# A later place for the token list of the next expert pass

## The chip, the cores and the metric

The kernel runs on one core of one Trainium2 chip. The metric is the device time of one execution in microseconds (us), as the median of several runs. TensorE multiplies matrices, ScalarE and VectorE work on elements, GpSimd does small sums and issues the indexed transfers, SyncE issues the plain ones.

## The reference

One decoder layer and a final RMSNorm, for 512 tokens of width 1024. Attention and retention come first, then a mixture of experts, which is most of the time: each token goes to 4 of 32 experts.

```python
logits = (x2d @ w_router) + b_router
top_val, top_idx = lax.top_k(logits, TOP_K)          # 4 of 32
gates = softmax(top_val)
# the (token, expert) pairs are sorted by expert and cut into blocks of 128
h = xb @ w_in[e] + b_in[e]                            # 128x1024 @ 1024x2048
glu = minimum(h[:, ::2], 7.0)
lin = clip(h[:, 1::2], -7.0, 7.0)
act = glu * sigmoid(1.702 * glu) * (lin + 1.0)
y = act @ w_out[e] + b_out[e]                         # 128x1024 @ 1024x1024
# y * gate is summed over a token's four experts and added to x
```

All is float32.

## The kernel before, in words

The mixture runs in passes. A pass is one expert and up to 128 of its tokens. With these inputs there are 33: pass 0 is written out, passes 1 to 32 are the loop over `one_pass`, and what is left of the last pass follows behind the loop.

**Chunks.** A pass takes twelve chunks of weights of 1 MB (128 x 2048 floats). Chunks 0 to 3 are the first half of the up projection, 4 to 7 the down projection of the pass before, 8 to 11 the second half of the up projection. SyncE loads them into a ring of six slots, and a load waits until the slot's last chunk has been split. ScalarE rounds a chunk to its high part (`make_hi`), VectorE subtracts this from the chunk, which gives the low part (`make_lo`, here called a split, line 1435). Three buffers hold each kind of part. TensorE multiplies with them (`product`, lines 801, 803 and 809): eight matmuls with the high part, then four with the low part (809), and this frees the buffer.

**The tokens of the next pass.** While pass p runs, the tokens of pass p + 1 are found and fetched, over four engines:

1. GpSimd, `prepare_list(p + 1)`: `slot_from`, the place of each token in the pass (line 1618).
2. VectorE, `slots_one_hot(p + 1)`: a one-hot matrix of `slot_from` (line 1419).
3. TensorE, `token_list(p + 1)`: four matmuls of this matrix with the route table, 4 columns wide, into bank 6 (line 768).
4. VectorE, `read_list(p + 1)`: three small copies out of the bank, of which the last is `token_next` (lines 1427 to 1430).
5. GpSimd, `gather(p + 1)`: an indexed transfer of 128 rows of 4 KB, 512 KB in all, to `x_rows` (line 1632).
6. TensorE, `x_transposes(p + 1, 0)` and `(p + 1, 1)`: eight transposes of these rows, ahead of chunk 10 and chunk 11 of pass p (line 776). The first waits for `idx_ready` and `gathered`.
7. ScalarE and VectorE make the high and low parts of x (`x_hi`, `x_lo`) at the beginning of pass p + 1.

Each engine works through a queue whose order is written out by hand in its own `one_pass`. On GpSimd the order is `prepare_list(p + 1)`, `gather(p + 1)`, `scatter(p - 1)` (an indexed store of finished rows, line 1639, behind ScalarE's `scale_rows`), `pick(p + 1)`, a wait until the scatter has landed, and `keep_lists`. So the next `prepare_list` stands behind the landing of a scatter.

On VectorE stand beside the splits: `swiglu(p - 1, 1)` and `swiglu(p, 0)`, three instructions each (lines 1447, 1448, 1451), and `act_lo`, the low part of the transposed activations (line 1456).

Of the kernel before, what the change touches and what calls it, by code (L numbers as in the profile page):

```python
# [107 lines left out]
def build(nc, x, positions, norm1_g, w_in, lambda_q1, lambda_k1, lambda_q2, lambda_k2, diff_norm_g,  # L108
# [3 lines left out]
    with ctx:  # L112
# [9 lines left out]
        def wait(eng, semaphore, value):  # L122

            if not (isinstance(value, int) and value <= 0):
                eng.wait_ge(semaphore, value)
# [307 lines left out]
        def by_pass(eng, body):  # L433

            with eng.Fori(1, MAX_PASSES) as p:
                with eng.If(p < passes[eng]):
                    body(p)
# [101 lines left out]
        def _(pe):  # L539
# [224 lines left out]
            def token_list(p):  # L764

                pe.wait_ge(onehot_ready, p + 1)
                for i in range(NT):
                    mm = pe.matmul(bank[6][:, 0:4], onehot[:, i, :], route_cur[:, i, :],  # L768
                                   start=(i == 0), stop=(i == NT - 1))
                mm.then_inc(list_ready, 1)  # L770

            def x_transposes(p, a):
                if a == 0:
                    pe.wait_ge(gathered, 16 * (p + 1))
                for k in range(KH):
                    mm = pe.transpose(bank[6 + a][:, k * P:(k + 1) * P],  # L776
                                      x_rows[:, (a * KH + k) * P:(a * KH + k + 1) * P], ident)
                mm.then_inc(x_transposed, 1)
# [16 lines left out]
            def product(p, j, dst, k0, left_hi, left_lo, start, stop):  # L795
                c = Step(p, j)
                pe.wait_ge(hi_made, c.number + 1)
                for k in range(2):
                    for f in range(2):
                        cols = slice(f * 512, (f + 1) * 512)  # L800
                        pe.matmul(dst[:, f, :], left_hi[:, k0 + k, :], hi[c.buffer][:, k, cols],  # L801
                                  start=(start and k == 0), stop=False)
                        pe.matmul(dst[:, f, :], left_lo[:, k0 + k, :], hi[c.buffer][:, k, cols],  # L803
                                  start=False, stop=False)
                pe.wait_ge(lo_made, c.number + 1)
                for k in range(2):
                    for f in range(2):
                        cols = slice(f * 512, (f + 1) * 512)
                        mm = pe.matmul(dst[:, f, :], left_hi[:, k0 + k, :], lo[c.buffer][:, k, cols],  # L809
                                       start=False, stop=(stop and k == 1))  # L810
                mm.then_inc(chunk_used, 1)

            def bias_of_half(g):
                for f in range(2):
                    at_f = (2 * g + f) * 512
                    pe.matmul(pair[g][:, f, :], pick_bias, b_in_parts[:, at_f:at_f + 512], start=True, stop=False)

            def up(p, g, k):
                product(p, g * SECOND + k, pair[g], 2 * k, xT_hi, xT_lo, False, k == QUARTERS - 1)

            def down(p, j, k):
                product(p, j, pair[2], 2 * k, actT_hi, actT_lo, k == 0, k == QUARTERS - 1)

            def act_transposes(p, g):
                pe.wait_ge(act_ready, p * 2 + (g + 1))
                for n in range(4):
                    mm = pe.transpose(bank[7][:, n * P:(n + 1) * P], act_rows[:, g, n * P:(n + 1) * P], ident)  # L827
                mm.then_inc(act_transposed, 1)

            def first_half(p, before):  # L830
                pe.wait_ge(pick_ready, p + 1)
                if before:
                    pe.wait_ge(half_read, p * 2 - 1)
                bias_of_half(0)
                pe.wait_ge(xT_lo_made, p * 2 + 1)
                up(p, 0, 0)
                up(p, 0, 1)
                token_list(p + 1)
                pe.wait_ge(xT_lo_made, p * 2 + 2)
                up(p, 0, 2)  # L840
                if before:
                    act_transposes(p - 1, 1)
                up(p, 0, 3)

            def second_half(p, before):
                if before:
                    pe.wait_ge(half_read, p * 2)
                bias_of_half(1)
                up(p, 1, 0)
                act_transposes(p, 0)  # L850
                up(p, 1, 1)
                pe.wait_ge(idx_ready, p + 2)
                x_transposes(p + 1, 0)
                up(p, 1, 2)
                pe.wait_ge(actT_lo_made, p * 2 + 1)
                x_transposes(p + 1, 1)
                up(p, 1, 3)

            def one_pass(p):
                first_half(p, True)  # L860
                pe.wait_ge(down_banks_free, p)
                pe.wait_ge(actT_lo_made, p * 2 - 1)
                down(p, DOWN, 0)
                down(p, DOWN + 1, 1)
                pe.wait_ge(actT_lo_made, p * 2)
                down(p, DOWN + 2, 2)
                down(p, DOWN + 3, 3)
                second_half(p, True)

            first_half(0, False)  # L870
            second_half(0, False)
            by_pass(pe, one_pass)
            done = after_last(pe)
# [243 lines left out]
        def _(dve):  # L1117
# [123 lines left out]
            for i in range(NT):  # L1241
# [6 lines left out]
                if i >= 1:  # L1248

                    j = i - 1  # L1250
# [165 lines left out]
            def slots_one_hot(p):  # L1416
                wait(dve, list_ready, p)
                dve.wait_ge(route_ready, p + 1)
                dve.tensor_tensor(onehot, slot_id.unsqueeze(1).to_broadcast([P, NT, SLOTS]),  # L1419
                                  slot_from[:, :].unsqueeze(2).to_broadcast([P, NT, SLOTS]), ALU.is_equal)\  # L1420
                    .then_inc(onehot_ready, 1)

            def read_list(p):
                dve.wait_ge(list_ready, p + 1)
                wait(dve, gathered, 16 * p)
                wait(dve, lists_kept, p)
                chain(dve.tensor_scalar(list_next[:, 0:1], bank[6][:, 0:1], NOWHERE, None, ALU.add))
                chain(dve.tensor_reduce(list_next[:, 1:2], bank[6][:, 2:4], AX_X, ALU.add))
                chain.settle()
                dve.tensor_copy(token_next[:, :], bank[6][:, 1:2]).then_inc(idx_ready, 1)  # L1430

            def make_lo(p, j):
                c = Step(p, j)
                dve.wait_ge(hi_made, c.number + 1)
                dve.tensor_tensor(lo[c.buffer], raw[c.slot], hi[c.buffer].bitcast(F32), ALU.subtract).then_inc(lo_made, 1)  # L1435
# [7 lines left out]
            def swiglu(p, g):  # L1443
                glu, shifted = (pair[g].rearrange("p b (c a) -> p a b c", a=2)[:, a] for a in range(2))
                gate, line, result = (m.rearrange("p (b c) -> p b c", b=2) for m in (sig, lin, act_rows[:, g, :]))
                dve.wait_ge(sig_ready, p * 2 + (g + 1))
                chain(dve.tensor_scalar(line, shifted, LIMIT + 1.0, 1.0 - LIMIT, ALU.min, ALU.max))
                dve.scalar_tensor_tensor(gate, glu, LIMIT, gate, ALU.min, ALU.mult).then_inc(half_read, 1)
                chain.settle()
                dve.wait_ge(half_read, p * 2 + (g + 1))  # L1450
                dve.scalar_tensor_tensor(result, gate, ACT_LIMIT, line, ALU.min, ALU.mult).then_inc(act_ready, 1)
# [7 lines left out]
            def one_pass(p):  # L1459
                x_lo(p, 0)  # L1460
                make_lo(p, 0)
                make_lo(p, 1)
                x_lo(p, 1)
                make_lo(p, 2)
                slots_one_hot(p + 1)
                swiglu(p - 1, 1)
                make_lo(p, 3)
                read_list(p + 1)
                make_lo(p, 4)
                make_lo(p, 5)  # L1470
                act_lo(p - 1, 1)
                make_lo(p, 6)
                swiglu(p, 0)
                for j in range(7, 11):
                    make_lo(p, j)
                act_lo(p, 0)
                make_lo(p, 11)
# [14 lines left out]
            load_pass_count(dve)  # L1492
            x_lo(0, 0)
            make_lo(0, 0)
            slots_one_hot(1)
            make_lo(0, 1)
            x_lo(0, 1)
            make_lo(0, 2)
            make_lo(0, 3)
            read_list(1)  # L1500
            make_lo(0, 8)
            make_lo(0, 9)
            swiglu(0, 0)
            make_lo(0, 10)
            act_lo(0, 0)
            make_lo(0, 11)
# [203 lines left out]
```

## Time and profile before

| | |
|---|---|
| median of 3 runs | 1662.37 us (1658.98 to 1664.15) |
| the profiled execution, its own time | 1664.15 us |
| its span, first to last instruction | 1662.4 us |
| TensorE busy in the span | 1536.2 us, 92% |
| VectorE busy | 1321.1 us, 79% |
| ScalarE busy | 1006.7 us, 61% |
| GpSimd busy | 312.0 us, 19% |
| mean granted clock of TensorE | 0.955 |
| passes of the loop | about 420 to 1600 us |

The profile is one execution, and all times in it count from its first instruction. A row of the timeline has the start, the length, the engine, the line of the kernel, the operation, its tiles (written<-read), its count, and in brackets how long the engine was idle before and what ended it. Names of tiles are the program's: `split` are the buffers of high and low parts, `ring` the raw chunks, `pair` the accumulators, `operands` the transposed x, the activations and the one-hot, `work` the general space in which `x_rows` lies. The granted clock is 1.00 at full rate.

### The profile page before, as it was taken

What the parts mean: (1) busy time and instruction counts of PE and PEld (TensorE: products, weight loads), DVE (VectorE), ACT (ScalarE), POOL (GpSimd) and SP (SyncE); (2) the same over time, 40 slices, a digit from 0 to 9 for tenths busy, and PEclk for the clock granted to TensorE, in tenths of its full rate; (3) what the DMA queues carried; (4) which work ended last, traced back from release to release, by engine and by line L of the source; (5) the groups of instructions that cost most, each with busy time, mean ns of one, the idle gap of its engine ahead of it and who ended that gap; (6) DMA issues with size and microseconds to landing.
All of it is one profiled execution on the core that took longest, in us unless ns stands there. A gap on an engine that the chain in (4) does not pass through costs nothing.

```text
span 1662.4 us, 23889 instructions
## 1 busy us (share of the span) xinstructions
PE 1536.2 (92%) x7535; PEld 1252.7 (75%) x7535; DVE 1321.1 (79%) x1260; ACT 1006.7 (61%) x897; POOL 312.0 (19%) x376
## 2 busy tenths in 40 slices
PE   3999777978999999999999999999999999999982
PEld 2999556756878877777777777778777777787761
DVE  4543562358989999989989999989899999899886
ACT  5221451225777777777777777777767777777752
POOL 0000312002121211221221221222222111212212
PEclk8999796977999999999999999999999999999996
DMA  8210601015999999999999999999999999999984
GB/s 258 87 42 1 253 1 32 26 38 197 360 353 358 348 353 356 367 364 358 365 367 341 357 355 359 371 351 366 358 370 337 356 355 369 358 356 368 362 311 180
DMA packets 141837, 476.45 MB, mean 287 GB/s; under 512 B 12785, under 2 KB 29809, under 8 KB 141745
## 3 DMA queue, kind: packets, MB, share of 16 engines
q1 hardware_dynamic: 128096, 445.23, 71.8%
q0 software_dynamic: 10128, 28.06, 5.2%
q10 hardware_dynamic: 3584, 2.78, 0.5%
q8 instruction: 18, 0.29, 0.1%
q14 instruction: 11, 0.08, 0.0%
HBM read 463.45 MB, written 21.50 MB: 292 GB/s over the span
## 4 chain that ended last, share of the span: by engine, by line
PE 55%; DMA 19%; issue 13%; DVE 4%; ACT 4%; POOL 2%; POOLq 2%; SPq 0%; ACTq 0%; DVEq 0%
DMA expert_rows<-work,dest_cur 17%; PE pair L801 12%; PE pair L809 12%; PE pair L803 12%; PE pair L693 4%; PE pair L560 3%; PE pair L564 3%; PE pair L559 3%; ACT work L1062 2%; DVE operands L1419 1%; DMA ring<-in_w_in 1%; PE pair L768 1%; POOLq L1607 1%; PE pair L827 1%; PE pair L738 1%
## 5 line engine op out<-in xcount | busy, mean ns | idle before, releaser
L1435 DVE TENSOR_TENSOR split<-ring,split 128x2048 fp32r<-128x2048 f32 x396 | 895.2, 2287 | 79.8 <-ACT split L1036 78.6
L1036 ACT CAST split<-ring 128x2048 fp32r<-128x2048 f32 x396 | 757.3, 1913 | 246.5 <-PE pair L809 241.8
L801 PE MATMUL pair<-split,operands 128*128 128x512 f32 x1584 | 642.4, 406 | 7.7 <-issue 7.7
L803 PE MATMUL pair<-split,operands 128*128 128x512 f32 x1584 | 626.8, 396 | 0.0
L809 PE MATMUL pair<-split,operands 128*128 128x512 f32 x1584 | 434.2, 395 | 0.0
L801 PEld LDWEIGHTS pair<-split,operands 128*128 128x128 f32 x1584 | 298.9, 189 | 72.7 <-issue 8.1
L809 PEld LDWEIGHTS pair<-split,operands 128*128 128x128 f32 x1584 | 297.9, 188 | 73.3
L803 PEld LDWEIGHTS pair<-split,operands 128*128 128x128 f32 x1584 | 299.2, 189 | 64.8
L1639 POOL DMA_INDIRECT expert_rows<-work,dest_cur x33 | 58.9, 1784 | 477.3 <-PE pair L809 454.6
L1632 POOL DMA_INDIRECT work<-h_rows,token_next x34 | 76.7, 2256 | 234.5 <-DVE token_next L1430 229.4
L559 PE MATMUL pair<-split,operands 128*128 128x256 f32 x384 | 95.9, 283 | 9.4 <-issue 9.4
L560 PE MATMUL pair<-split,operands 128*128 128x256 f32 x384 | 95.8, 288 | 0.0
L1042 ACT CAST operands<-pair 128x512 fp32r<-128x512 f32 x66 | 38.8, 587 | 89.9 <-PE pair L776 47.6
L559 PEld LDWEIGHTS pair<-split,operands 128*128 128x128 f32 x384 | 73.8, 192 | 9.6 <-issue 9.6
L1645 POOL CAST dest_cur<-list_mid 128x1 int32<-128x1 f32 x33 | 32.5, 985 | 232.7 <-DMA expert_rows<-work,dest_cur 232.7
L1196 DVE COPY work<-pair 128x256 f32<-128x256 f32 x24 | 10.2, 424 | 80.4 <-PE pair L564 80.4
L1613 POOL COPY first_cur<-work 128x1 f32 (+1 forms) x34 | 66.5, 1957 | 39.7 <-issue 31.2
L560 PEld LDWEIGHTS pair<-split,operands 128*128 128x128 f32 x384 | 73.4, 191 | 0.0
L693 PE MATMUL pair<-late_ring,work 128*128 128x256 f32 x256 | 59.6, 396 | 4.6 <-issue 2.9
L693 PEld LDWEIGHTS pair<-late_ring,work 128*128 128x128 f32 x256 | 50.8, 200 | 13.2 <-issue 3.7
L1056 ACT CAST operands<-pair 128x512 fp32r<-128x512 f32 x66 | 38.3, 581 | 34.7 <-PE pair L827 34.7
L935 ACT COPY work<-pair 128x256 f32<-128x256 f32 x24 | 8.9, 372 | 82.6 <-PE pair L564 82.6
(210 smaller groups left out, 1305.4 us busy)
## 6 DMA issues: line engine op xcount, KB each, us to landing
ring<-in_w_moe_in SPq DMA_DIRECT2D x264, 1024.0 KB, 8.8
ring<-in_w_moe_out SPq DMA_DIRECT2D x132, 1024.0 KB, 8.4
ring<-in_w_in SPq DMA_DIRECT2D x12, 1024.0 KB, 10.4
ring<-expert_rows SPq DMA_DIRECT2D x3, 2048.0 KB, 8.0
late_ring<-in_w_o SPq DMA_DIRECT2D x4, 1024.0 KB, 9.4
resid<-in_x SPq DMA_DIRECT2D x4, 512.0 KB, 6.2
h_rows<-work ACTq DMA_DIRECT2D x4, 512.0 KB, 2.7
late_ring<-expert_rows SPq DMA_DIRECT2D x4, 512.0 KB, 5.6
```

What stands on the lines that cost most here:

```text
L559: pe.matmul(dst, hT_hi[:, k, at_i], w_hi[s][:, k, :], start=(k == 0), stop=False)
L560: pe.matmul(dst, hT_lo[:, k, at_i], w_hi[s][:, k, :], start=False, stop=False)
L564: mm = pe.matmul(dst, hT_hi[:, k, at_i], w_lo[s][:, k, :], start=False, stop=(k == KT - 1))
L693: mm = pe.matmul(dst, mixT[:, i % 2, k, :], slot(s)[:, k, :], start=(k == 0), stop=(k == KT - 1))
L801: pe.matmul(dst[:, f, :], left_hi[:, k0 + k, :], hi[c.buffer][:, k, cols], start=(start and k == 0), stop=False)
L803: pe.matmul(dst[:, f, :], left_lo[:, k0 + k, :], hi[c.buffer][:, k, cols], start=False, stop=False)
L809: mm = pe.matmul(dst[:, f, :], left_hi[:, k0 + k, :], lo[c.buffer][:, k, cols], start=False, stop=(stop and k == 1))
L1036: act.copy(hi[c.buffer], raw[c.slot]).then_inc(hi_made, 1)
L1435: dve.tensor_tensor(lo[c.buffer], raw[c.slot], hi[c.buffer].bitcast(F32), ALU.subtract).then_inc(lo_made, 1)
L1613: chain(pool.tensor_copy(first_cur[:, :], col(pass_first, p)))
L1632: pool.indirect_dma_start(out=x_rows, out_offset=None, in_=h2_dram, in_offset=bass.IndirectOffsetOnAxis(ap=token_next[:, 0:1], axis=0))\
L1639: pool.indirect_dma_start(out=y_dram, in_=y_rows, in_offset=None, out_offset=bass.IndirectOffsetOnAxis(ap=dest_cur[:, 0:1], axis=0), bound ...
```

## The change

Three hand-written orders are edited; no instruction is added or dropped.

- TensorE: `token_list(p + 1)` moves from between up chunks 1 and 2 to behind the first down chunk (chunk 4). In pass 0 it moves to behind the first half.
- VectorE: `slots_one_hot(p + 1)` moves from behind split 2 to behind split 4, and `read_list(p + 1)` from behind split 3 to behind split 7. In pass 0 the one-hot moves to behind split 2, and the reading to behind `swiglu(0, 0)`.

```diff
@@ TensorE, first_half
                 up(p, 0, 0)
                 up(p, 0, 1)
-                token_list(p + 1)
                 pe.wait_ge(xT_lo_made, p * 2 + 2)
                 up(p, 0, 2)
@@ TensorE, one_pass
                 down(p, DOWN, 0)
+                token_list(p + 1)
                 down(p, DOWN + 1, 1)
@@ TensorE, pass 0
             first_half(0, False)
+            token_list(1)
             second_half(0, False)
@@ VectorE, one_pass
                 make_lo(p, 2)
-                slots_one_hot(p + 1)
                 swiglu(p - 1, 1)
                 make_lo(p, 3)
-                read_list(p + 1)
                 make_lo(p, 4)
+                slots_one_hot(p + 1)
                 make_lo(p, 5)
                 act_lo(p - 1, 1)
                 make_lo(p, 6)
                 swiglu(p, 0)
-                for j in range(7, 11):
+                make_lo(p, 7)
+                read_list(p + 1)
+                for j in range(8, 11):
                     make_lo(p, j)
@@ VectorE, pass 0
             make_lo(0, 0)
-            slots_one_hot(1)
             make_lo(0, 1)
             x_lo(0, 1)
             make_lo(0, 2)
+            slots_one_hot(1)
             make_lo(0, 3)
-            read_list(1)
             make_lo(0, 8)
             make_lo(0, 9)
             swiglu(0, 0)
+            read_list(1)
             make_lo(0, 10)
```

## Rows read from the trace of the kernel before

**Rows 1.** The page's chain that ended last, by line.

```profile
DMA expert_rows<-work,dest_cur 17%; PE pair L801 12%; PE pair L809 12%; PE pair L803 12%; PE pair L693 4%; PE pair L560 3%; PE pair L564 3%; PE pair L559 3%; ACT work L1062 2%; DVE operands L1419 1%; DMA ring<-in_w_in 1%; PE pair L768 1%; POOLq L1607 1%; PE pair L827 1%; PE pair L738 1%
```

**Rows 2.** One stretch: length, busy by engine, granted clock, DMA share, GB/s.

```profile
902.00:940.00 38.00, 37.71 (x173) 30.30 (x172) 34.68 (x27) 27.61 (x21) 8.49 (x11) 1.00 0.97 359
```

**Rows 3.** TensorE's waits in 420 to 1600: us, times, longest.

```profile
PE pair L768 <- DVE operands L1419: 8.7, 30, 0.3
```

**Rows 4.** Timeline of TensorE over one pass.

```profile
895.16 0.60 PE L776 MATMUL pair<-cst,work 128*128 128x128 f32 x4
...
906.77 1.10 PE L809 MATMUL pair<-split,operands 128*128 128x512 f32 x4
...
908.95 0.40 PE L803 MATMUL pair<-split,operands 128*128 128x512 f32 x1
...
925.03 1.09 PE L809 MATMUL pair<-split,operands 128*128 128x512 f32 x4
...
932.46 0.60 PE L776 MATMUL pair<-cst,work 128*128 128x128 f32 x4
```

**Rows 5.** Timeline of TensorE in pass 0.

```profile
397.52 1.09 PE L809 MATMUL pair<-split,operands 128*128 128x512 f32 x4
...
399.13 0.39 PE L803 MATMUL pair<-split,operands 128*128 128x512 f32 x1
...
411.53 0.60 PE L776 MATMUL pair<-cst,work 128*128 128x128 f32 x4
```

**Rows 6.** Timeline of GpSimd: gathers (L1632), slot_from (L1618), a scatter (L1639).

```profile
428.93 2.26 POOL L1632 DMA_INDIRECT work<-h_rows,token_next  x1 [17.50 <-DVE token_next L1430]
...
907.08 0.29 POOL L1618 TENSOR_SCALAR slot_from<-pos_cur,first_cur 128x4 f32<-128x4 f32 x1 [0.21 <-POOL pos_cur L1615]
913.50 2.30 POOL L1632 DMA_INDIRECT work<-h_rows,token_next  x1 [6.12 <-DVE token_next L1430]
929.99 1.57 POOL L1639 DMA_INDIRECT expert_rows<-work,dest_cur  x1 [14.18 <-PE pair L809]
...
1584.67 2.30 POOL L1632 DMA_INDIRECT work<-h_rows,token_next  x1 [6.13 <-DVE token_next L1430]
```

**Rows 7.** Timeline of VectorE: end of pass 0's swiglu, then one pass.

```profile
407.49 0.69 DVE L1451 SCALAR_TENSOR_TENSOR work<-work 128x512 f32<-128x512 f32 x1
...
904.28 2.29 DVE L1435 TENSOR_TENSOR split<-ring,split 128x2048 fp32r<-128x2048 f32 x1 [0.83 <-ACT split L1036]
907.41 0.69 DVE L1419 TENSOR_TENSOR operands<-work,slot_from 128x512 fp32r<-128x512 f32 x1 [0.84 <-POOL slot_from L1618]
908.02 0.68 DVE L1447 TENSOR_SCALAR work<-pair 128x512 f32<-128x512 f32 x1
...
910.01 2.28 DVE L1435 TENSOR_TENSOR split<-ring,split 128x2048 fp32r<-128x2048 f32 x1
...
912.57 4.49 DVE L1435 TENSOR_TENSOR split<-ring,split 128x2048 fp32r<-128x2048 f32 x2
916.98 0.68 DVE L1456 TENSOR_TENSOR operands<-pair,operands 128x512 fp32r<-128x512 f32 x1
...
921.77 8.89 DVE L1435 TENSOR_TENSOR split<-ring,split 128x2048 fp32r<-128x2048 f32 x4
```

**Rows 8.** The gathers' line and the scatters': from issue to landing.

```profile
L1632 POOL DMA_INDIRECT work<-h_rows,token_next x34: 1072/2288/2320, 380.0 to 1584.7; - x34
...
DMA to landing us min/median/max: 4.4/10.8/11.4
...
L1639 POOL DMA_INDIRECT expert_rows<-work,dest_cur x33: 1309/1585/8722, 445.8 to 1633.3; - x33
...
DMA to landing us min/median/max: 7.5/9.1/10.9
```

**Rows 9.** Issues of transfers in 420 to 1600: the gathers' median us to landing.

```profile
work<-h_rows,token_next POOLq DMA_INDIRECT x32, 10.8
```

**Rows 10.** Stretches ahead of the passes: length, TensorE busy, granted clock, DMA, GB/s.

```profile
214.00:217.00 3.00, 1.29 (x9) 1.00 0.01 3
218.00:221.00 3.00, 3.00 (x14) 0.50 0.00 0
237.00:241.00 4.00, 1.86 (x22) 1.00 0.00 0
```

## The prediction

> **What bounds the kernel now.** I read the page first, then the busy times of one stretch, the waits, and one pass instruction by instruction. The page's chain [rows 1] puts 17% of the span on the scatter of expert rows, which invites the thought that the scatter is the bound. The table of a stretch says otherwise [rows 2]: in 38 us TensorE is busy 37.71, VectorE 34.68, ScalarE 27.61, at full clock. The passes are bound by TensorE. The chain runs over the scatter only because slot_from stands behind it on GpSimd, and the one-hot behind slot_from, and the one small wait that TensorE has in a pass is for the one-hot: 30 passes, 0.29 us each [rows 3].
>
> The gathers, one per pass, run from 428.93 to 1584.67 us, 31 periods [rows 6]: a pass takes 37.28 us. The loop has 32 of them [rows 9], behind pass 0.
>
> **What the old place costs.** From the last block of matmuls of up chunk 1 to the second matmul of up chunk 2, over the list and its wait, it takes 2.18 us (906.77 to 908.95) [rows 4]. In pass 0 the list doesn't wait, and the same stretch takes 1.61 us (397.52 to 399.13) [rows 5]. So the wait costs 0.57 us, more than the 0.29 that is booked as idle. What is late is slot_from: GpSimd's sum starts at 907.08 [rows 6], VectorE's one-hot at 907.41, after 0.84 us of idle [rows 7].
>
> **The change, part by part.** *The list matmuls, behind the first down chunk.* Four matmuls are moved, none added. The one-hot is made two splits and a swiglu later, while slot_from comes where it did, and nothing waits. 0.57 us in 30 passes: -17 us. VectorE loses its 0.84 us too, which TensorE doesn't feel.
>
> *VectorE's order.* Would TensorE now wait for a low part? I laid the new order out for the pass whose first x transposes were at T = 895.16 [rows 4]. The split of chunk 2 starts at 904.28, T + 9.12 [rows 7]. Steps from start to start in the same rows: a split 2.22 us (8.89 for four), a swiglu 1.99 (908.02 to 910.01), the one-hot 0.61 (907.41 to 908.02), the low part of the activations the same (0.68 busy against 0.69), the reading of the list 0.34 (910.01 to 912.57, less a split). Behind split 2 come swiglu, splits 3 and 4, one-hot, split 5, low part, split 6, swiglu, split 7: it ends at T + 9.12 + 13.32 + 3.98 + 0.61 + 0.61 = T + 27.6. TensorE's matmuls with that low part were at 925.03 [rows 4], less 0.57 T + 29.3. In the trace split 7, the first of the four at 921.77, ended at T + 28.8. So the reordering costs nothing; TensorE's own work covers it by 1.7 us.
>
> *The reading of the list, and what hangs on it.* This part decides. It now stands behind split 7, not split 3. It is done, and the next split starts, at T + 28.0, where it was 912.57, T + 17.4. GpSimd starts the gather 0.93 us after that point (913.50) [rows 6, 7]: at T + 28.9. TensorE wants the rows for its next x transposes. Those came at 932.46, T + 37.3 [rows 4], and the gather had landed at about T + 29.1; that is 8 us of cover. Without the wait for the one-hot TensorE comes at T + 36.7. So the gather has 7.8 us to be hidden in, and the gathers take 10.8 us from issue to landing at the median, 4.4 to 11.4 [rows 8].
>
> I take 10.8, because the surroundings are alike: today the gather starts 1.2 us behind the end of split 3, which frees a ring slot for SyncE's next load, with splits following; in the new order the same is true of split 7, and the stream of weights (359 GB/s [rows 2]) goes on. The 4.4 us is the one gather that runs before that stream starts. The landing is at T + 39.7, with 0.1 for TensorE to start T + 39.8: it waits 3.0 us in each pass. The high parts, splits and next list all start from these transposes, so the wait is not caught up. It is the period: 39.8 us against 37.28, +2.5 in 32 passes, **+80 us** (the 17 us are inside this). Bounds from rows: 4.4 us, hidden, and 11.4, 0.6 more per pass, +19 us. The scatter's 7.5 to 10.9, median 9.1 [rows 8], lies between.
>
> *What is queued behind the moved wait.* On GpSimd the gather stands ahead of the previous pass's scatter, which started at 929.99 [rows 6], T + 34.8, less 0.57; the gather at T + 28.9 leaves 5 us, and slot_from behind the scatter has gained some 5 us. On TensorE the rest of the pass is behind the transposes; on ScalarE the high part of x and behind it that of the next chunk 0; SyncE's loads wait for splits and slip with them.
>
> By the Trainium skill (DMA: Bandwidth & Descriptors, Anatomy of one DMA) a transfer issued from GpSimd takes about 2.0 us and its bytes over 436 GB/s, for 512 KB an estimated 3.2 us. The 4.4 us gather may agree; those under the stream don't, at 10.8. By the page this wait would not exist and the sum would be some 12 us below before.
>
> *Pass 0.* It loses its cover too. The read now follows swiglu(0, 0), whose last step ends at about 408.1 [rows 7], less 0.4 since the list no longer stands ahead of chunk 2; issue at about 409. At today's 10.8, or a little less, it lands at 418 to 420; the transposes were at 411.53 [rows 5]: **+7 us**, once.
>
> *TensorE's clock.* Today it never falls in the loop. A wait of 3 us in each pass may make it. Rows go both ways [rows 10]: in 214 to 217 TensorE was idle 1.7 us of 3, and in 218 to 221, fully busy, it was granted 0.50, which is 1.2 GHz; in 237 to 241 it was idle 2.1 us of 4 and kept 1.00, 2.4 GHz. An uninterrupted 3.0 us is worse than either. Three us at half clock cost 1.5 us of matmuls. They come right behind the transposes, where ScalarE and VectorE wait for TensorE's chunks, so they lengthen the period. I take 1.6 us in four passes of five, 1.3 x 32, **+42 us**, and 2 for pass 0. Bounds: 0, and, down for 6 us, 3 us a pass.
>
> **Sum.** 80 + 7 + 42 + 2 = 131 us over the profiled execution's own 1664.15: 1795. The median of the three is 1.8 us below that execution: 1793 us.
>
> **Rivals.**
> *The wait comes and the clock stays.* For it: the stretch that kept 1.00 [rows 10], and that the passes never lose it today. Against: the stretch that fell. 80 + 7: 1749 us.
> *Faster: the gather is hidden.* It would have to land within 7.8 us. For it: 4.4 us undisturbed, and a fastest scatter of 7.5 [rows 8]. Against: the median of 10.8 over the loop's 32 [rows 9]. Gain and loss balance at 10.8 - 2.5, less 0.2 for pass 0's share: 8.1 us; below that it decides. -17 and 2 to 6 for pass 0: about 1649 us. The figure of the Trainium skill's page on DMA leads here too.
> *A shorter wait.* The longer period gives the transfers room, and the gather goes like the scatter, 9.1 us: wait 1.3, period +0.8, 26 + 7, 1695 us.
> *A longer one.* Landing at 11.4, or the clock down for twice as long: 1815 to 1845.
>
> **How the numbers follow.** Wait with a falling clock 0.47 (1770 to 1820); with a clock that holds 0.24 (1735 to 1765); shorter wait 0.12 (1670 to 1730); longer 0.08; hidden 0.07; balanced near 8.1 us 0.02. The predicted time is that of the likeliest. The range of 1735 to 1825 leaves out the shorter wait, the hidden one and much of the longest. A measurement of this kernel can tell a change of over 0.3%, 5 us, from none. From the same cases: faster 0.07, same 0.02, slower 0.91.
>
> **What would show it.** In the profile after: no wait of the list matmuls for the one-hot in any pass, and the stretch over the chunk border back at full speed (else the first step is wrong); a new wait of about 3 us of the first x transposes for the gather in each pass, and one of 7 us in pass 0; gathers 39.8 us apart where the clock holds and 41.4 where it falls; still 10.8 us to landing; a granted clock below 1.00 behind the waits; a weight stream of about 359 x 37.3 / 41 = 325 GB/s. I am wrong if the gather takes under 8 us at its new place, if VectorE gets from split 2 to the list in less than 18.9 us, or if the clock holds.

## The result, and the profile after

The changed kernel takes 1744.88 us (1737.98 to 1756.62), the kernel before 1663.26 us in the same comparison: a ratio of 1.0501, 95% interval 1.0437 to 1.0565. It is slower by 82 us. The profiled execution took 1740.34 us, with a span of 1738.5; against the profile before that is 76.2 us more.

Start with the page's chain, as before the change.

```profile
DMA work<-h_rows,token_next 18%; DVE split L1436 15%; PE pair L801 5%; PE pair L803 5%; PE pair L809 4%; ACT split L1037 4%; PE pair L693 3%; PE pair L559 3%; PE pair L564 3%; PE pair L560 3%; DVE work L1448 2%; DVE work L1449 2%; PE pair L776 2%; DVE operands L1457 1%; DMA expert_rows<-work,dest_cur 1%
```

Against [rows 1] the transfer in the chain is another one: the gather of tokens (h_rows by token_next), no longer the scatter. And VectorE's splits have come in with 15%: the chain now leaves TensorE, runs through VectorE's splits to the reading of the list, and through the gather back. The share of the transfer hardly moved, 17% to 18%, and yet behind the first stood a wait of 0.3 us in a pass, and the second is the bound. A share of the chain says what the path runs over, not what it costs.

The waits of TensorE in the passes (420 to 1680 us), which answer [rows 3]:

```profile
PE pair L776 <- DMA work<-h_rows,token_next: 61.7, 32, 2.8
```

The wait for the one-hot is gone from all passes. In its place the first transposes wait for the gather in all 32. The border at which the list now stands takes 1.62 us (944.35 to 945.97), against 2.18 in [rows 4] and 1.61 in [rows 5]: the first step of the prediction, as it was forecast.

```profile
944.35 1.09 PE L809 MATMUL pair<-split,operands 128*128 128x512 f32 x4
945.28 0.50 PE L768 MATMUL pair<-operands 128*128 128x4 f32 x4
945.65 0.48 PE L801 MATMUL pair<-split,operands 128*128 128x512 f32 x1
945.97 0.39 PE L803 MATMUL pair<-split,operands 128*128 128x512 f32 x1
```

The same pass on VectorE, then GpSimd's gathers (L1634) and a scatter (L1641), which answer [rows 7] and [rows 6]:

```profile
933.01 2.29 DVE L1436 TENSOR_TENSOR split<-ring,split 128x2048 fp32r<-128x2048 f32 x1 [0.82 <-ACT split L1037]
...
941.62 0.68 DVE L1420 TENSOR_TENSOR operands<-work,slot_from 128x512 fp32r<-128x512 f32 x1
...
949.22 2.29 DVE L1436 TENSOR_TENSOR split<-ring,split 128x2048 fp32r<-128x2048 f32 x1
...
951.67 0.16 DVE L1431 CAST token_next<-pair 128x1 int32<-128x1 f32 x1
```

```profile
913.88 2.28 POOL L1634 DMA_INDIRECT work<-h_rows,token_next  x1 [20.17 <-DVE token_next L1431]
...
952.70 2.30 POOL L1634 DMA_INDIRECT work<-h_rows,token_next  x1 [20.18 <-DVE token_next L1431]
958.15 1.31 POOL L1641 DMA_INDIRECT expert_rows<-work,dest_cur  x1 [3.15 <-PE pair L809]
...
993.30 2.29 POOL L1634 DMA_INDIRECT work<-h_rows,token_next  x1 [20.41 <-DVE token_next L1431]
```

And on TensorE, two neighbouring waits of the first transposes, and what follows the second:

```profile
923.84 0.66 PE L776 MATMUL pair<-cst,work 128*128 128x128 f32 x4 [1.87 <-DMA work<-h_rows,token_next]
...
962.90 0.66 PE L776 MATMUL pair<-cst,work 128*128 128x128 f32 x4 [2.10 <-DMA work<-h_rows,token_next]
...
964.58 0.63 PE L801 MATMUL pair<-split,operands 128*128 128x512 f32 x1
965.00 0.63 PE L803 MATMUL pair<-split,operands 128*128 128x512 f32 x1
...
968.64 0.40 PE L801 MATMUL pair<-split,operands 128*128 128x512 f32 x1
968.88 0.39 PE L803 MATMUL pair<-split,operands 128*128 128x512 f32 x1
```

With T = 923.84 the gather starts at 952.70, T + 28.9. Split 2 starts at T + 9.2, and from there to token_next it is 18.8 us. The distance from gather to gather is 38.82 us, then 40.60. The second of these contains the wait behind which the clock fell: matmuls start 0.42 us apart at 964.58, and 0.24 us apart at 968.64. The table of stretches shows it as the granted clock:

```profile
964.00:967.00 3.00, 3.00 (x9) 0.50 1.02 415
968.00:971.00 3.00, 3.00 (x17) 1.00 0.95 328
```

Of the 31 periods between the loop's gathers 18 are under 40 us, with a mean of 38.64, and 13 above, with a mean of 40.77. The granted clock falls in these 13 and in no other. Before, the mean was 37.28.

The 2.13 us between the two means are not all the clock's, because the waits in the 13 were also longer: 2.30 us at the mean, against 1.69. The rows above show how to part the two. The period from 913.88 contains the wait of 1.87 us, and 38.82 less 1.87 is 36.95. The period from 952.70 contains the wait of 2.10 us, and 40.60 less 2.10 is 38.50. Over all periods a period less its wait is 36.95 us where the clock held (36.92 to 36.97 in the 18) and 38.47 where it fell. So a fallen clock costs 1.5 us, and the rest is the wait.

The gather's own row, against 4.4/10.8/11.4 in [rows 8]:

```profile
DMA to landing us min/median/max: 4.4/9.9/10.8
```

**Where the 76 us are.** With the mean wait of 1.93 us a period at full clock is 38.9 us, 1.6 above that of before: 52 us in 32. The clock is 1.52 us in 13 passes, 20 us. In pass 0 the transposes wait 7.5 us:

```profile
413.76 1.08 PE L776 MATMUL pair<-cst,work 128*128 128x128 f32 x4 [7.51 <-DMA work<-h_rows,token_next]
```

What this costs in all comes from the starts of the gathers. From gather 0 to the loop's first it was 48.9 us before (380.0 to 428.93 [rows 6, 8]) and is 69.6 now (374.84 to 444.47); 10.5 of this is the gather's later place in the pass (T + 28.9 for T + 18.3), so pass 0 lost some 10 us. These are 82 us; the profiled execution also began its expert passes 5.1 us earlier than that of before. The change doesn't touch this: gather 0 starts at 375.0 in the next experiment too, whose code up to there is that of the kernel before.

### The profile page after: what moved, and what is told of

Read it like the earlier page. It is cut to its first block, busy times and chain, and to the rows that moved or that the text cites. A ratio compares the mean times of both kernels' runs of the same rounds, so it can differ in the third digit from the quotient of the medians.

```text
span 1738.5 us, 23889 instructions
## 1 busy us (share of the span) xinstructions
PE 1551.9 (89%) x7535; PEld 1265.9 (73%) x7535; DVE 1327.1 (76%) x1260; ACT 1006.6 (58%) x897; POOL 307.0 (18%) x376
## 4 chain that ended last, share of the span: by engine, by line
PE 32%; DVE 26%; DMA 19%; issue 15%; ACT 6%; ACTq 1%; DVEq 1%; POOLq 0%; SPq 0%; POOL 0%
DMA work<-h_rows,token_next 18%; DVE split L1436 15%; PE pair L801 5%; PE pair L803 5%; PE pair L809 4%; ACT split L1037 4%; PE pair L693 3%; PE pair L559 3%; PE pair L564 3%; PE pair L560 3%; DVE work L1448 2%; DVE work L1449 2%; PE pair L776 2%; DVE operands L1457 1%; DMA expert_rows<-work,dest_cur 1%
## 5 line engine op out<-in xcount | busy, mean ns | idle before, releaser
L801 PE MATMUL pair<-split,operands 128*128 128x512 f32 x1584 | 653.6, 413 | 7.7 <-issue 7.7
L803 PE MATMUL pair<-split,operands 128*128 128x512 f32 x1584 | 637.5, 402 | 0.0
L809 PE MATMUL pair<-split,operands 128*128 128x512 f32 x1584 | 436.8, 397 | 0.0
L801 PEld LDWEIGHTS pair<-split,operands 128*128 128x128 f32 x1584 | 305.5, 193 | 74.5 <-issue 8.1
L809 PEld LDWEIGHTS pair<-split,operands 128*128 128x128 f32 x1584 | 301.1, 190 | 74.3
L803 PEld LDWEIGHTS pair<-split,operands 128*128 128x128 f32 x1584 | 305.8, 193 | 66.7
L1634 POOL DMA_INDIRECT work<-h_rows,token_next x34 | 76.6, 2253 | 707.8 <-DVE token_next L1431 702.7
L1043 ACT CAST operands<-pair 128x512 fp32r<-128x512 f32 x66 | 38.7, 587 | 167.7 <-PE pair L776 125.2
L776 PE MATMUL pair<-cst,work 128*128 128x128 f32 x272 | 45.9, 296 | 69.2 <-DMA work<-h_rows,token_next 69.2
L776 PEld LDWEIGHTS pair<-cst,work 128*128 128x128 f32 x272 | 33.2, 148 | 89.5 <-DMA work<-h_rows,token_next 75.6
L1441 DVE TENSOR_TENSOR operands<-pair,operands 128x512 fp32r<-128x512 f32 x66 | 45.3, 687 | 50.0 <-ACT operands L1043 50.0
L559 PEld LDWEIGHTS pair<-split,operands 128*128 128x128 f32 x384 | 73.1, 190 | 7.6 <-issue 7.6
L560 PEld LDWEIGHTS pair<-split,operands 128*128 128x128 f32 x384 | 73.9, 192 | 0.0
L1641 POOL DMA_INDIRECT expert_rows<-work,dest_cur x33 | 50.7, 1536 | 125.6 <-PE pair L809 101.3
L1197 DVE COPY work<-pair 128x256 f32<-128x256 f32 x24 | 10.2, 424 | 79.8 <-PE pair L564 79.8
L693 PE MATMUL pair<-late_ring,work 128*128 128x256 f32 x256 | 60.3, 399 | 4.6 <-issue 2.9
```

Source lines behind the costliest of these rows:

```text
L559: pe.matmul(dst, hT_hi[:, k, at_i], w_hi[s][:, k, :], start=(k == 0), stop=False)
L560: pe.matmul(dst, hT_lo[:, k, at_i], w_hi[s][:, k, :], start=False, stop=False)
L693: mm = pe.matmul(dst, mixT[:, i % 2, k, :], slot(s)[:, k, :], start=(k == 0), stop=(k == KT - 1))
L776: mm = pe.transpose(bank[6 + a][:, k * P:(k + 1) * P], x_rows[:, (a * KH + k) * P:(a * KH + k + 1) * P], ident)
L1634: pool.indirect_dma_start(out=x_rows, out_offset=None, in_=h2_dram, in_offset=bass.IndirectOffsetOnAxis(ap=token_next[:, 0:1], axis=0))\
L1641: pool.indirect_dma_start(out=y_dram, in_=y_rows, in_offset=None, out_offset=bass.IndirectOffsetOnAxis(ap=dest_cur[:, 0:1], axis=0), bound ...
```

## Experiments

Below, a period is the distance from one gather of the loop to the next. The comparisons share runs of the kernel before on the same chip, 1664.14 us in the first group and 1660.47 in the second.

### The reading alone

```diff
 (the kernel before, VectorE's one_pass)
                 make_lo(p, 3)
-                read_list(p + 1)
                 make_lo(p, 4)
...
-                for j in range(7, 11):
+                make_lo(p, 7)
+                read_list(p + 1)
+                for j in range(8, 11):
```

> The kernel before, with one thing of the change done in the loop: the reading of the list goes behind split 7. TensorE's list and the one-hot stay where they were, and so does pass 0. Theory: the reading alone carries the loss; a wait for the gather of about 2 us in each pass and a falling clock in some, about 1735 us (pass 0's 10 us are missing), and the one-hot's wait may go by itself since the period is longer. Rival (the moved matmuls are the cause): within 0.5% of before.

Measured: 1749.72 us, ratio 1.0508 (1.0486 to 1.0531). One line moved on VectorE gives the whole loss; TensorE's order and the one-hot are those of the kernel before. It is 15 us above the forecast, and the periods tell why: the clock fell in 19 of 31, not 13, at 1.5 us each, and the waits were 2.15 us at the mean, not 1.93. The one-hot's wait is absent from TensorE's waits, as was thought possible.

```profile
PE pair L776 <- DMA work<-h_rows,token_next: 68.9, 32, 3.0
```

### The reading undone, behind split 6

```diff
 (the changed kernel, VectorE's one_pass)
                 make_lo(p, 6)
+                read_list(p + 1)
                 swiglu(p, 0)
-                make_lo(p, 7)
-                read_list(p + 1)
-                for j in range(8, 11):
+                for j in range(7, 11):
```

> The changed kernel, with one thing undone in the loop: the reading of the list stands behind split 6, ahead of swiglu(p, 0), not behind split 7. TensorE's order and the one-hot stay as changed. Theory: the reading is 4.2 us earlier, the gather starts at T + 24.6 and, at 9.9 to 10.8 us, lands by T + 35.4, ahead of T + 36.7. The wait for the gather is gone from the loop, no clock falls, the 17 us come in, pass 0's 10 us stay: about 1655 us. Rival (the list matmuls between the down chunks, or the one-hot's new place, cost something themselves): it stays well above 1663, toward 1745.

Measured: 1652.19 us, ratio 0.9937 (0.9918 to 0.9956), and a period of 36.75 us in every pass. This is faster than before though the list matmuls stand between the down chunks as in the changed kernel and pass 0 has its wait. So TensorE's part of the change was good, and only the reading's place was bad. The forecast was 1655.

The issue of the gather is a surprise here. It takes 1.06 us on GpSimd, not 2.29, and the landing comes after 8.5 us:

```profile
953.29 0.16 DVE L1431 CAST token_next<-pair 128x1 int32<-128x1 f32 x1
953.37 0.68 DVE L1448 TENSOR_SCALAR work<-pair 128x512 f32<-128x512 f32 x1
953.96 0.68 DVE L1449 SCALAR_TENSOR_TENSOR work<-pair,work 128x512 f32<-128x512 f32 x1
```

```profile
954.33 1.05 POOL L1633 DMA_INDIRECT work<-h_rows,token_next  x1 [12.40 <-DVE token_next L1431]
```

The list is read ahead of a swiglu, and the issue begins beside an instruction of it that takes one input from the accumulators (L1449). In the loops of all the others it begins beside a split, which reads both inputs from SBUF, and it ends 0.9 us behind the end of that split, in every pass. The gather's landing, counted from the end of its issue, is 7.4 us here and 7.7 in the changed kernel: the earlier landing is the shorter issue for the most part.

### One place later only

```diff
 (the kernel before; TensorE's first_half)
                 up(p, 0, 1)
-                token_list(p + 1)
                 pe.wait_ge(xT_lo_made, p * 2 + 2)
                 up(p, 0, 2)
+                token_list(p + 1)
 (VectorE's one_pass)
                 make_lo(p, 2)
-                slots_one_hot(p + 1)
                 swiglu(p - 1, 1)
+                slots_one_hot(p + 1)
                 make_lo(p, 3)
-                read_list(p + 1)
                 make_lo(p, 4)
+                read_list(p + 1)
```

> The kernel before, with the list moved by one place only, in the loop: on VectorE the one-hot goes behind swiglu(p - 1, 1) and the reading behind split 4, on TensorE the list matmuls go behind up chunk 2. Pass 0 is as before. Theory (the loss is the gather's lost cover, the gain is the one-hot's wait): the one-hot's wait of 0.57 us disappears from 30 passes, the reading is at about T + 18.4, the gather starts at T + 19.3 and lands by T + 30, 6 us early; no wait for it. About 17 us less than before, 1646. Rival (any later place costs, since the reordering itself hurts VectorE or TensorE): at or above 1663.

Measured: 1647.8 us, ratio 0.9889 (0.9873 to 0.9906), faster than both kernels. The period is 36.68 us in every pass, 0.60 less than before. TensorE has no wait left in the loop, and over the same 38 us as in [rows 2] all of them are busy:

```profile
902.00:940.00 38.00, 38.00 (x175) 30.86 (x175) 35.37 (x27) 27.48 (x21) 9.16 (x11) 1.00 0.99 363
```

### The dose: behind the swiglu, and behind split 8

Both are the changed kernel with the reading elsewhere in the loop.

```diff
 (read_behind_swiglu)
                 swiglu(p, 0)
-                make_lo(p, 7)
                 read_list(p + 1)
-                for j in range(8, 11):
+                for j in range(7, 11):
 (read_behind_split_8)
                 make_lo(p, 7)
+                make_lo(p, 8)
                 read_list(p + 1)
-                for j in range(8, 11):
+                for j in range(9, 11):
```

> The changed kernel, the reading of the list one place earlier in the loop: behind swiglu(p, 0), ahead of split 7. It ends at about T + 25.8, the gather starts at T + 26.7 and TensorE comes at T + 36.7, 10.0 us later. Theory (what counts is issue to landing against what is left): with a landing of 9.9 as in the changed kernel or 8.5 as with the reading behind split 6, it is just hidden, period 36.7 to 36.8, about 1655 us; with today's 10.8 a wait of 0.8, 1680. Rival (anything behind swiglu costs its full 2 us a pass): over 1710.

Measured: 1668.09 us, ratio 1.0035 (1.0021 to 1.0050), period 37.13. It lies between the forecasts for a landing of 9.9 us (1655) and of 10.8 (1680), and so does the landing, 10.2 us at the median. It was not quite hidden: 15 of the 32 transposes waited.

```profile
PE pair L776 <- DMA work<-h_rows,token_next: 8.0, 15, 1.0
```

> The changed kernel, the reading of the list one split later still in the loop: behind split 8. Theory: the gather starts 2.2 us later in the pass, at about T + 31.1, and with 9.9 us to landing the period is about 40.9 at full clock against 38.64, and the wait 4.2 us instead of 2; the clock falls behind more of the waits. 32 x 2.2 = 71 us or more over the changed kernel: 1815 to 1850. Rival (the transfer speeds up as the traffic thins out, and takes back part): under 1800.

Measured: 1899.07 us, ratio 1.1415 (1.1376 to 1.1454), 49 us beyond the upper end of the forecast. The period is 44.38 us, 4.9 over the changed kernel's mean. Of these 3.2 are the wait, 5.1 us at the mean and not 1.9: the split gives 2.2, and the landing, which now takes 11.0 us, gives 1.0. The other 1.7 are the clock. It fell in every pass, and it was low for 6.8 us each time, where it was low for 3.4 us in the changed kernel. A period less its wait is 39.25 us, so it cost 2.3 us in each pass, against 1.5 in 13 of 31.

Neither theory had the longer landing, nor the longer time at the low clock. The transfers didn't speed up as the weights' stream thinned (301 GB/s); the gather's landing grew. What is different is that the scatter's issue now follows 3.3 us behind the gather's (5.5 in the changed kernel). In the trace, packets of the scatter start before the gather has landed in every pass, 45 of them at the median; in the changed kernel they do so in 12 of 32 passes, 26 of them at most. That fits, but a gather that lands late for another reason would overlap more with the scatter too, and which is the cause wasn't tried.

```profile
951.58 1.12 PE L776 MATMUL pair<-cst,work 128*128 128x128 f32 x4 [6.05 <-DMA work<-h_rows,token_next]
...
995.27 1.11 PE L776 MATMUL pair<-cst,work 128*128 128x128 f32 x4 [5.05 <-DMA work<-h_rows,token_next]
```

Two stretches, the end of the first wait and what follows it, both at the low clock:

```profile
948.50:951.50 3.00, 0.00 (x0) 0.00 (x0) 0.00 (x0) 0.00 (x0) 0.00 (x0) 0.50 0.98 340
951.50:954.50 3.00, 2.92 (x9) 2.54 (x10) 0.69 (x1) 1.77 (x2) 0.14 (x2) 0.50 1.04 425
```

```profile
939.64 2.31 POOL L1635 DMA_INDIRECT work<-h_rows,token_next  x1 [26.96 <-DVE token_next L1431]
942.89 1.31 POOL L1642 DMA_INDIRECT expert_rows<-work,dest_cur  x1 [0.95 <-PE pair L809]
```

The four places of the reading, in the order of the pass (behind split 6, behind the swiglu, behind split 7, behind split 8), give mean periods of 36.75, 37.13, 39.53 and 44.38 us. Up to a point a later place is free. Behind it the wait grows by what the gather starts later, more or less by how its landing changes, and the clock comes on top.

### The wait filled

```diff
 (the changed kernel, x_transposes)
                 if a == 0:
+                    if not isinstance(p, int):        # in the loop
+                        for n in range(FILL):         # 8, and 4 in the other
+                            pe.matmul(bank[6], b_in_parts[:, 0:P], b_in_parts[:, 0:512], start=True, stop=True)
                     pe.wait_ge(gathered, 16 * (p + 1))
```

> The changed kernel, with eight matmuls of 512 columns that nobody reads put ahead of the wait for the gather in the loop, 1.9 us at full clock, into the bank that the transposes write next. TensorE then has work in the stretch in which it waited. Theory (the wait costs 1.36 us a pass, and the clock that falls behind some waits another 2.1 us in 13 of 31): the period stays at about 38.6 us in all passes, the clock never falls in the loop, and the kernel gets some 25 us faster than the changed one, about 1718 us, although it does more. Rival (the wait is all, the clock falls without a cost or is not due to idle time): 1745 or more.

Measured: 1724.93 us, ratio 1.0363 (1.0328 to 1.0398), which is about 20 us less than the changed kernel, with 256 matmuls more. No period is above 40 us; the mean is 38.97. The expectation counted 28 us for the clock, with the longer waits inside; the 20 are what the clock alone takes in the account above. In the two stretches below the granted clock is 1.00, and TensorE's idle time is all but gone:

```profile
900.00:940.00 40.00, 40.00 (x183) 1.00 0.96 343
940.00:980.00 40.00, 39.85 (x183) 1.00 0.97 344
```

A TensorE that is busy 40 us of 40 is here a TensorE that waits, filled up with matmuls whose result nobody reads.

> As with the wait filled, but four matmuls that nobody reads in place of eight, 0.9 us, so that about 1 us of idle time is left in each pass. Theory (the clock falls for the idle time, not for the late rows): fewer passes over 40 us than in the changed kernel, or none, 1718 to 1735 us. Rival (any wait for the gather lets the clock fall, however short): 12 or more passes over 40 us, about 1745.

Measured: 1725.96 us, ratio 1.0399 (1.0381 to 1.0416). Again no period above 40 us, mean 38.88, with about 1 us idle left per pass (31.7 us in 32 waits, none over 2.1). The mean period of both, 38.88 and 38.97, is the 38.9 us that the changed kernel has without its falls. So the late gather costs the same with or without the filling, and the 1.5 us on top come with the clock, which fell in no pass once half of the idle time was filled.

### Pass 0

The changed kernel, with the three orders of pass 0 put back.

```diff
 (TensorE)
                 up(p, 0, 1)
+                if not before:
+                    token_list(p + 1)
...
             first_half(0, False)
-            token_list(1)
             second_half(0, False)
 (VectorE, pass 0)
             make_lo(0, 0)
+            slots_one_hot(1)
...
-            slots_one_hot(1)
             make_lo(0, 3)
+            read_list(1)
...
             swiglu(0, 0)
-            read_list(1)
```

> The changed kernel, with pass 0's three orders as in the kernel before. Theory: the wait of 7.5 us of the transposes in pass 0 is gone, and from the first gather of pass 0 to the second of the loop it takes about 10 us less; the loop keeps its waits and its falling clock, some 1735 us. Rival (pass 0's late start shifts nothing, as the loop swallows it): the distance from gather 1 to gather 2 stays the same beside the moved issue.

Measured once: 1721.51 us. From gather 0 to the loop's first it takes 60.3 us against 69.6, so pass 0 had cost 9.3 us. The loop took 15 us less, though its code is the same: the clock fell in 6 periods of 31, not 13, which is 11 us, and the waits were 1.8 us at the mean, not 1.9. Against this stand 5.1 us by which gather 0 started later. How many waits end in a fallen clock differs between kernels whose loops are the same.

### Half the weights' stream

Both kernels load half of each chunk and multiply what the slots held, so they leave half of the weights out. The packets of the stream are as many as before, and each has half the bytes.

```diff
-                sp.dma_start(raw[c.slot], src)...
+                sp.dma_start(raw[c.slot][:, :, 0:512], src[:, :, 0:512])...
```

> The changed kernel, in which SyncE's loads in the loop fetch only half of each chunk of weights (512 of 1024 columns of each row); the products run over what the slots held, so half of the weights are left out of the computation. The gather is the same. Theory (the gather's 9.9 us are mostly the stream of weights in the same transfer engines, against 4.4 us undisturbed): with half the stream it lands in 5 to 7.5 us, under the 7.8 us it has, the wait is gone, the period is 36.7 and the kernel some 1655 to 1670 us. Rival (the 9.9 us are GpSimd's own work and a fixed cost in the loop): landing at 9 to 10 us and a period of 38.6 or more.

Measured once: 1656.27 us. The mean period is 37.0 us. The landing took 7.8 us at the median, against 9.9, so 12 waits were left, of 6.4 us together.

```profile
DMA to landing us min/median/max: 4.4/7.8/8.9
```

> The kernel before with the same halved loads, which leave the same half of the weights out. It shows the gather at the old place and whether the passes are bound by TensorE or by the transfers. Theory: landing 5 to 8.5 us instead of 10.8, period 36.7 to 37.3, as slot_from comes a little earlier behind a faster scatter and the one-hot's wait may vanish by itself: 1645 to 1663 us. Rival: 10.8 us and an unchanged period.

Measured once: 1648.5 us, with 7.8 us to landing and a period of 36.75. The one-hot's wait is gone with it. The old wait hung on the stream too: the scatter landed after 5.7 us, not 9.1, and slot_from stands behind it on GpSimd. With half the bytes the kernel before is bound by TensorE alone in the loop, and the changed one is left with those 6.4 us and with pass 0.

## Why the prediction was right, and where it was off

1. *The one-hot's wait, 0.57 us in 30 passes.* Right. It is gone from the waits, and the period without any wait is 36.68 us, 0.60 under before (one place later only). The first step is worth what it was said to be.
2. *VectorE's new order costs TensorE nothing.* Right. There is no wait of TensorE for a low part, and the kernel with the reading behind split 6 shows the rest of the order at work with a period of 36.75.
3. *The reading moves the gather to T + 28.9, by 18.9 us of VectorE's chain.* Right: T + 28.9 and 18.8.
4. *The gather takes 10.8 us to land.* Off, and this is the first of two terms that were mis-sized. It takes 9.9. The waits were 1.9 us long at the mean, not 3.0, the period without the clock is 38.9 and not 39.8, and the term of 80 us measured 52. I took the median of the old place because the surroundings seemed alike; the old place itself had the longest landing but one. It lies within the prediction's bounds of 4.4 and 11.4. With half the stream the landing is 7.8 us at both places, which speaks for the stream as what sets the two apart; how it does so stays open.
5. *The wait isn't caught up.* Right. A period at full clock is its wait and 36.95 us, in all 18, and the dose shows it.
6. *The clock falls behind four waits of five, 1.6 us each.* Half right. The price was near, 1.5 us, and the count was not, which is the second: it fell in 13 of 31, 20 us and not 42. The waits were shorter than those for which the four of five were said.
7. *Pass 0, 7 and 2 us.* Some 10 us in the difference of the two profiles, 9.3 by the experiment.

The sum forecast +131 us and 1793; measured were +82 and 1745. The direction, the place of the wait and a clock that falls behind it were right. Two terms were too large, the wait by 28 us and the clock by 22. The measured time lies in the stated range, but below the 1770 to 1820 of the case held likeliest. It comes close to the rival with a clock that holds (1749), but by luck: the wait was smaller than in that rival, and the clock fell. The estimate that follows the Trainium skill (DMA: Bandwidth & Descriptors, Anatomy of one DMA), 3.2 us, is near what the one undisturbed gather needs behind its issue, 4.4 less 1.07; under the full stream it is 7.6, and under half the stream 5.5 (7.8 less 2.3). The measurement decides, and with it the sign of the result.

## What to carry to other kernels

An instruction that starts a transfer has a latest place: the time of its consumer, less the landing under the traffic of that stretch, less the time to issue it. Before moving such a link later to be rid of a small wait elsewhere, subtract; here 8 us of cover were given up for 0.6 us, where giving up 1 us or so gained the same 0.6. Where a wait appears in a loop that was bound by TensorE, count the clock with it. And before you put a price on the clock, take the wait out of each period: passes in which it falls can also be those with the longer waits.

## What the runs showed of the hardware

- The time to issue the gather on GpSimd goes with what VectorE does beside it: 2.3 us where it begins beside a split (two inputs from SBUF), ending 0.9 us behind that split, and 1.06 us where it begins beside a swiglu instruction that reads an accumulator. The one gather that runs with VectorE idle takes 1.07. By the Trainium skill (SBUF — State Buffer, Who interferes with whom) a VectorE instruction with two SBUF inputs contends with a GpSimd instruction that reads SBUF. The same section infers that such a tensor_tensor leaves the making of a transfer's descriptors alone; the 2.3 us beside the split against 1.06 don't bear that out, and the measurement decides.
- The gather of 512 KB lands after 4.4 us with no stream beside it, 7.8 with 191 GB/s, and 8.5 to 11.0 with 300 to 365 GB/s. The longest, 11.0, came with the least of these, 301 GB/s, so the rate of the stream alone doesn't set it; the place in the pass matters too. The 7.8 is from two kernels whose stream has smaller packets as well.
- After waits of about 2 us the clock fell to 0.50 in some passes and not in others of the same kernel (13, 19 and 6 of 31 periods in three kernels with the same reading). In the changed kernel it fell with waits of 1.9 to 2.8 us and held with waits of 0.8 to 2.3. With waits of 4.3 to 6.1 us it fell in all. It cost 1.5 us a time, and 2.3 us behind the longest waits, where it was low about twice as long and part of that lay in the wait itself.
